# Half of the weight loads of a hybrid decoder layer issued from ScalarE's queue instead of SyncE's

## The chip, the cores and the metric

The kernel runs on all 8 cores of one Trainium2 chip. Each core computes its own part of the tokens and reads all weights for itself from HBM; the cores do not exchange data. The metric is the device time of the slowest core, in microseconds.

## The reference

One inference step of one layer of a decoder trunk. The prompt has 512 tokens of width 2048, and eight further samples bring one token each. Float32 throughout, cut to what the weights are used for:

```python
h = rmsnorm(x, norm1)
z = h @ w_in                                # 2048 -> 3848, split among three mixers
mix = concat(gated_mlp(z), window_attention(z), mlstm(z)) @ w_out    # 2048 -> 2048
x = x + mix
z = rmsnorm(x, norm2) @ w_up                # 2048 -> 11264
zc = conv_b + sum(zp[:, j:j + T] * conv_w[j] for j in range(3))      # causal, over tokens
g, a = split(zc, 2)
x = x + (silu(g) * a) @ w_down              # 5632 -> 2048
```

## The kernel before

Each core owns 64 prompt tokens (with two in front for the convolution) and one sample, 70 columns in the later stages. What dominates is reading the weights: they are packed on the host into 178 **units** of 128 partitions x 2048 float32, 1 MiB (1.0486 MB) each, in the order of use. Units 0 to 29 are `w_in`, 30 to 45 `w_out` (`U_OUT` = 30), and 46 to 177 the feed-forward part (`U_FFN` = 46, `UNITS` = 178): 22 groups of four `w_up` units and two `w_down` units, interleaved so that the convolution and the gate of a group are made while the `w_down` units of the group before are multiplied.

**Splits.** A float32 product is made from three faster ones. ScalarE copies each half unit to a rounded float32r value, the upper split `w_hi` (`hi_half`, L909); VectorE subtracts it from the unit in place, the lower split `low_ring` (L1216); TensorE multiplies the upper split by both parts of the tokens (L572) and the lower by the upper part (L576), 12 matmuls of 512 columns for a unit. After the last matmul of a half, TensorE adds 1 to the semaphore `half_used`.

**Places.** A unit is loaded into one of 13 places in SBUF: five of `ring`, three of `ring_e`, three of `ring_h`, one of `ring_v` and one of `ring_o`. A list made ahead of time (`place_of`, `load_after`) gives each unit the place that comes free first; from unit 49 on this is the place of the unit 13 before. So `ring_v` takes units 33, 46, 59, 72 and so on, and the tile name of a row tells which unit is meant. Each place has a semaphore of its own, which the landing of its load raises by 16.

**Queues.** SyncE issues all loads of units one after another (`load`, L471 waits for the place, L474 issues). ScalarE's program runs the splits in the order of units. After the splits of unit n (`hi(n)`, from unit 36 on in the loop at the end of its block) it does what `ACT_AFTER` lists for n: evacuate and scale a group's product (`z_out`, L1126), copy it after its transposition (`z_in`, L1135), begin the convolution (L1145), SiLU (L1151), the upper split of the gate (L1157). The upper splits have six places, so a split waits for `half_used` to be six halves behind it. VectorE's program has the same order. In the profile, ScalarE's DMA queue is q10 and SyncE's is q1; ScalarE's queue carries `param` (1187 KB, issued at 34 us), smaller inputs and the outputs.

Of the kernel before, what the change touches and what calls it, by code (L numbers as in the profile page):

```python
# [70 lines left out]
U_FFN = U_OUT + KC  # L71
# [3 lines left out]
UNITS = U_FFN + NG * U_GRP  # L75
# [43 lines left out]
def hybrid_layer(nc, io):  # L119
# [185 lines left out]
    def s(name):  # L305

        if name not in sems:
            sems[name] = ctx.enter_context(nc.semaphore(name))
        return sems[name]
# [10 lines left out]
    unit_in = [s(f"unit_in{i}") for i in range(len(raw_places))]  # L320
# [4 lines left out]
    place_of, load_no, load_after = [], [], []  # L325
# [7 lines left out]
    def raw(n):  # L333
        return raw_places[place_of[n]][0]
# [107 lines left out]
    for g in range(NC4):  # L442
        n = U_OUT + 3 * NC4 + g
# [7 lines left out]
    for g in range(NG):  # L451


        n = U_FFN + unit_of("up", g, 3) + (1 if 0 < g < NG - 1 else 0)
# [9 lines left out]

    block = ctx.enter_context(nc.Block())

    @block.sync
    def _(sp):
        def load(u):
            if load_after[u]:  # L470
                sp.wait_ge(s("half_used"), load_after[u])  # L471
            if RAW + RAW_E <= place_of[u] < RAW + RAW_E + RAW_H and load_no[u] == 1:
                sp.wait_ge(s("h_own"), 1)
            sp.dma_start(raw(u), io["units"][u]).then_inc(unit_in[place_of[u]], 16)  # L474

        def load_x(piece):
            a, b = X_PIECES[piece]
            sp.dma_start(x[:, a:b, :], io["x"][:, a:b, :]).then_inc(s(f"x_in{piece}"), 16)

        def load_part(u, a, b):  # L480
            sp.dma_start(raw(u)[:, a:b], io["units"][u, :, a:b]).then_inc(first_in_part[u][PARTS.index((a, b))], 16)

        load_x(0)
        load_part(0, 0, COLS)
        load_x(1)
        load_part(1, 0, COLS)
        load_x(2)
        load_part(0, COLS, HALF)
        load_part(1, COLS, HALF)
        load_x(3)  # L490
        load_part(0, HALF, UNIT)
        load_part(1, HALF, UNIT)
        load_x(4)
        sp.dma_start(first[:], io["first"]).then_inc(s("first_in"), 16)
        for u in range(2, U_OUT + 8):
            load(u)

        sp.wait_ge(s("scores_read"), 8)
        sp.dma_start(x_tok[:], io["x_tok"]).then_inc(s("x_tok_in"), 16)
        for u in range(U_OUT + 8, UNITS):  # L500
            load(u)

    @block.tensor
    def _(pe):
# [393 lines left out]
    def _(act):  # L898
# [6 lines left out]
        def hi_half(n, half):  # L905
            act.wait_ge(*landed(n, half))
            if half_no(n, half) >= SPLITS:
                act.wait_ge(s("half_used"), half_no(n, half) - SPLITS + 1)
            nc.scalar.activation(split_at(n, half)[0], raw(n)[:, half * HALF:(half + 1) * HALF], ACT.Copy).then_inc(s("w_hi"), 1)  # L909
# [7 lines left out]
        def hi(n):  # L917

            hi_half(n, 0)
            hi_half(n, 1)  # L920
# [238 lines left out]
        def root2(_):  # L1159
            act.wait_ge(s("mean2"), 1)  # L1160
            nc.scalar.activation(small[:, 7:8], small[:, 5:6], ACT.Sqrt).then_inc(s("norm2_rooted"), 1)
# [3 lines left out]
        for n in range(U_OUT, UNITS + AFTER):  # L1165
            if U_OUT + 6 <= n < UNITS:
                hi(n)
            for name, g in ACT_AFTER.get(n, ()):
                work[name](g)
        act.wait_ge(s("c_end_read"), 1)  # L1170
# [35 lines left out]
    def _(dve):  # L1206
# [362 lines left out]
        def norm2(_):  # L1569
            dve.wait_ge(s("x_squared"), NC4)  # L1570
            link(nc.vector.tensor_reduce(out=small[:, 4:5], in_=small[:, 0:4], axis=AX_X, op=ADD))
            ts(small[:, 5:6], small[:, 4:5], 1.0 / D, EPS, MULT, ADD).then_inc(s("mean2"), 1)
            dve.wait_ge(s("norm2_rooted"), 1)
            nc.vector.reciprocal(small[:, 6:7], small[:, 7:8]).then_inc(s("rs2"), 1)

            nc.vector.memset(gate[:], 0.0)
# [52 lines left out]
def unit_of(kind, g, i):  # L1629


    if kind == "up":
        return U_GRP * g - (GJ if g else 0) - (GJ if g == NG - 1 else 0) + i
    return (U_GRP * g + 8 if g < NG - 3 else U_GRP * NG - GJ * (NG - g)) + i
# [22 lines left out]
def build_program():  # L1657
    nc = bass.Bass("TRN2", target_bir_lowering=False, dynamic_dma_scratch_size=256)
    shapes = {"units": [UNITS, P, UNIT], "x": [P, KC, XW], "first": [P, FIRST_N], "scale": [P, SCALE_N], "param": [P, PARAM_N], "rows": [4, ROWS_N],
              "bias": [QN, 8, 2, NK], "sinks": [QN, 8, 2], "bias_s": [8, 2, P], "sinks_s": [8, 2], "w_gate": [P, KC, GATE_W],  # L1660
              "x_tok": [NT, D]}
    outs = {"y": [NT, D], "kv_out": [P, 2, NS], "small_out": [P, SMALL_N], "m_out": [4, 2], "tail": [P, FC, 2, 5]}
    io = {n: nc.dram_tensor(n, shape, F32, kind="ExternalInput").ap() for n, shape in shapes.items()}
    io.update({n: nc.dram_tensor(n, shape, F32, kind="ExternalOutput").ap() for n, shape in outs.items()})
    hybrid_layer(nc, io)
    return nc
# [156 lines left out]
```

## Time and profile before

| | |
|---|---|
| Time, median of 3 runs | 657.54 us (654.25 to 715.58) |
| The profiled execution's own time | 657.43 us |
| Its span, slowest core (core 5) | 655.8 us |
| Spans of the eight cores | 647.9 to 655.8 us |
| Busy of the span | TensorE 94%, VectorE 86%, ScalarE 74%, GpSimd 4% |
| DMA | 196.15 MB, mean 299 GB/s |
| DMA queue q1 (SyncE) | 191.81 MB, 86.2% of 16 engines' span |
| DMA queue q10 (ScalarE) | 3.65 MB, 1.9% |

How to read it: the span is from the first to the last instruction of a core. A busy share is an average over stages with different limits, so the tables by stretch of time say more. "DMA share" is the mean busy share of the core's 16 DMA engines, and the GB/s are what they moved. "Us to landing" is the time from the issue of a transfer to its last byte, with all waiting behind earlier transfers in it.

### The profile page before, as it was taken

To read this page: it belongs to the slowest core of one execution; us is meant where nothing else is said; L and a number is where in the kernel's file an instruction comes from. 1 tells how busy PE (TensorE), PEld (TensorE's weight loads), DVE (VectorE), ACT (ScalarE), POOL (GpSimd) and SP (SyncE) were. 2 spreads that over 40 slices of the span, in tenths; PEclk is the share of its full clock that TensorE was granted. 3 is DMA by queue.
4 is the path that set the end of the run, shared out by engine and by line. 5 is a ranking of instruction groups with operands and counts; after the bars stand their busy time and mean duration, and the time that the engine had idled before them with its cause. 6 is when DMAs were issued, how large, how long until landed. Compare 5 with 4: busy or idle time off the path is not lost.

```text
span 655.8 us, 10971 instructions; the slowest of 8 cores (647.9 to 655.8 us)
## 1 busy us (share of the span) xinstructions
PE 617.4 (94%) x3125; PEld 418.4 (64%) x3125; DVE 562.7 (86%) x821; ACT 487.0 (74%) x699; POOL 25.4 (4%) x54
## 2 busy tenths in 40 slices
PE   2999999799999999889999999999999989989896
PEld 2997888598966656446666666666665555555453
DVE  2888886958898979799999999999989988888896
ACT  4862664546579777798888888888888788777773
POOL 0000000001000000000000000000000000000010
PEclk9999999899999999899999999999999999999998
DMA  8982576348899999999999999999999999999982
GB/s 199 350 273 88 174 253 193 144 177 290 282 320 341 333 343 347 342 331 344 338 344 351 330 336 341 340 347 338 334 334 345 341 349 329 331 345 346 335 311 73
DMA packets 28679, 196.15 MB, mean 299 GB/s; under 512 B 3490, under 2 KB 3754, under 8 KB 5446
## 3 DMA queue, kind: packets, MB, share of 16 engines
q1 hardware_dynamic: 27156, 191.81, 86.2%
q10 hardware_dynamic: 1466, 3.65, 1.9%
q8 instruction: 28, 0.46, 0.3%
q14 instruction: 29, 0.24, 0.1%
HBM read 194.14 MB, written 1.30 MB: 298 GB/s over the span
## 4 chain that ended last, share of the span: by engine, by line
PE 71%; DMA 19%; DVE 3%; ACT 3%; issue 2%; SPq 1%; POOL 0%; DVEq 0%; ACTq 0%; POOLq 0%
PE ps L572 33%; PE ps L576 17%; DMA ring_e<-units 10%; DMA ring<-units 7%; PE ps L550 4%; PE ps L547 3%; PE ps L557 2%; PE ps L518 2%; PE ps L555 2%; DMA x<-x 2%; ACT w_hi L909 2%; SPq L474 1%; PE ps L524 1%; PE ps L520 1%; DVE conv L1585 1%
## 5 line engine op out<-in xcount | busy, mean ns | idle before, releaser
L1216 DVE TENSOR_TENSOR low_ring<-ring,w_hi 128x1024 fp32r<-128x1024 f32 x162 | 191.2, 1218 | 22.0 <-ACT w_hi L909 21.4
L909 ACT ACTIVATE w_hi<-ring 128x1024 fp32r<-128x1024 f32 x162 | 164.0, 1051 | 55.9 <-PE ps L557 23.0
L572 PE MATMUL ps<-w_hi,h_hi 128*70 128x512 f32 x352 | 139.0, 395 | 2.3 <-ACT w_hi L909 2.3
L572 PE MATMUL ps<-w_hi,h_lo 128*70 128x512 f32 x352 | 139.0, 395 | 0.0
L1216 DVE TENSOR_TENSOR low_ring_e<-ring_e,w_hi 128x1024 fp32r<-128x1024 f32 x72 | 84.5, 1218 | 9.6 <-ACT w_hi L909 9.6
L1216 DVE TENSOR_TENSOR low_ring_h<-ring_h,w_hi 128x1024 fp32r<-128x1024 f32 x72 | 84.8, 1219 | 8.9 <-ACT w_hi L909 8.9
L909 ACT ACTIVATE w_hi<-ring_e 128x1024 fp32r<-128x1024 f32 x72 | 72.7, 1053 | 16.7 <-DMA ring_e<-units 7.3
L909 ACT ACTIVATE w_hi<-ring_h 128x1024 fp32r<-128x1024 f32 x72 | 72.1, 1049 | 5.8 <-DMA ring_h<-units 3.6
L572 PE MATMUL ps<-w_hi,gate_hi 128*70 128x512 f32 x176 | 70.6, 401 | 4.0 <-DVE gate_lo L1597 2.3
L572 PEld LDWEIGHTS ps<-w_hi,h_hi 128*70 128x70 f32 x352 | 49.3, 140 | 34.9 <-issue 3.6
L572 PEld LDWEIGHTS ps<-w_hi,h_lo 128*70 128x70 f32 x352 | 49.3, 140 | 32.2 <-issue 0.5
L572 PE MATMUL ps<-w_hi,gate_lo 128*70 128x512 f32 x176 | 69.7, 396 | 0.0
L576 PE MATMUL ps<-low_ring,h_hi 128*70 128x512 f32 x132 | 41.1, 393 | 1.4 <-DVE low_ring L1216 1.4
L550 PE MATMUL ps<-h_side,w_hi 128*128 128x396 f32 x160 | 41.8, 346 | 0.2 <-issue 0.2
L1585 DVE SCALAR_TENSOR_TENSOR conv<-zp,param,conv 128x68 f32<-128x68 f32 x176 | 39.1, 283 | 2.4
L572 PEld LDWEIGHTS ps<-w_hi,gate_hi 128*70 128x70 f32 x176 | 24.9, 141 | 19.3 <-issue 5.5
L1199 POOL COPY zp<-param 128x8 f32<-128x8 f32 x22 | 16.9, 770 | 461.8 <-ACT zp L1135 461.8
L572 PEld LDWEIGHTS ps<-w_hi,gate_lo 128*70 128x70 f32 x176 | 24.8, 141 | 14.4 <-issue 0.6
L1145 ACT ACTIVATE conv<-zp,param 128x68 f32<-128x68 f32 x88 | 31.6, 431 | 0.0
L547 PE MATMUL ps<-h_early,w_hi 128*128 128x318 f32 x128 | 29.8, 314 | 0.0
L576 PE MATMUL ps<-low_ring_e,h_hi 128*70 128x512 f32 x92 | 29.2, 399 | 0.6 <-DVE low_ring_e L1216 0.5
L1216 DVE TENSOR_TENSOR low_ring_v<-ring_v,w_hi 128x1024 fp32r<-128x1024 f32 x24 | 28.3, 1219 | 1.7 <-ACT w_hi L909 1.6
(322 smaller groups left out, 1018.4 us busy)
## 6 DMA issues: line engine op xcount, KB each, us to landing
ring<-units SPq DMA_DIRECT2D x81, 1024.0 KB, 15.1
ring_e<-units SPq DMA_DIRECT2D x36, 1024.0 KB, 19.2
ring_h<-units SPq DMA_DIRECT2D x36, 1024.0 KB, 22.3
ring_v<-units SPq DMA_DIRECT2D x12, 1024.0 KB, 22.4
ring_o<-units SPq DMA_DIRECT2D x11, 1024.0 KB, 23.1
x<-x SPq DMA_DIRECT2D x3, 1032.0 KB, 13.4
param<-param ACTq DMA_DIRECT2D x1, 1187.0 KB, 10.1
x<-x SPq DMA_DIRECT2D x2, 516.0 KB, 8.0
```

The costliest lines, as they stand in the source:

```text
L518: pe.matmul(ps[:, bank(u), 0:S0], w, h_early[:, k, i, :], start=(k == 0 and i == 0), stop=False, skip_group_check=True)
L547: pe.matmul(ps[:, bank(u), 0:S0], w, h_early[:, k, part, :], start=(k == 0 and part == 0), stop=False, skip_group_check=True)
L550: pe.matmul(side_out(u)[:, 0:2 * NS], w, h_side[:, k, :, :], start=(k == 0), stop=False, skip_group_check=True)
L555: pe.matmul(ps[:, bank(u), 0:S0], w, h_early[:, k, 0, :], start=False, stop=(k == KC - 1), skip_group_check=True)
L557: mm = pe.matmul(side_out(u)[:, 0:NS], w, h_side[:, k, 0, :], start=False, stop=(k == KC - 1), skip_group_check=True)
L572: pe.matmul(to, tokens(k, part), upper[:, i * cols:(i + 1) * cols], start=(start and part == 0), stop=False, skip_group_check=True)
L576: mm = pe.matmul(to, tokens(k, 0), lower[:, i * cols:(i + 1) * cols], start=False, stop=stop, skip_group_check=True)
L909: nc.scalar.activation(split_at(n, half)[0], raw(n)[:, half * HALF:(half + 1) * HALF], ACT.Copy).then_inc(s("w_hi"), 1)
L1145: nc.scalar.activation(conv[:, g % 2, i, b, :], zp[:, g % 2, i, b, HALO:NT], ACT.Identity, scale=taps[:, GJ * g + b, i, 2:3], bias=taps[:, ...
L1199: nc.gpsimd.tensor_copy(z[:, :, :, QN:QN + 2], conv_state[:, GJ * g:GJ * g + GJ, :, :].rearrange("p b i w -> p i b w"))\
L1216: tt(lower, raw(n)[:, half * HALF:(half + 1) * HALF], upper.bitcast(F32), SUB).then_inc(s("w_lo"), 1)
L1585: o = stt(out=c, in0=zp[:, g % 2, i, b, w:w + ND], scalar=taps[:, GJ * g + b, i, w:w + 1], in1=c, op0=MULT, op1=ADD)
```

## The change

From unit 49 on, each odd unit (65 of them, up to 177) is loaded through ScalarE's queue. ScalarE issues the load of unit n + 10 right behind the upper splits of unit n and ahead of what `ACT_AFTER` lists for n. It waits first for the same count of `half_used` as SyncE did. Even units and all before 49 stay with SyncE, in order. Places, semaphores and all other work are the same.

```diff
+    def by_act(u):
+
+        return u >= U_FFN + 2 and u % 2 == 1
+
     @block.sync
 ...
         for u in range(U_OUT + 8, UNITS):
-            load(u)
+            if not by_act(u):
+                load(u)
 ...
     @block.scalar
 ...
         for n in range(U_OUT, UNITS + AFTER):
             if U_OUT + 6 <= n < UNITS:
                 hi(n)
+            if n + 10 < UNITS and by_act(n + 10):
+                act.wait_ge(s("half_used"), load_after[n + 10])
+                act.dma_start(raw(n + 10), io["units"][n + 10]).then_inc(unit_in[place_of[n + 10]], 16)
             for name, g in ACT_AFTER.get(n, ()):
                 work[name](g)
```

## Rows read from the trace of the kernel before

**Rows 1.** The list of cores: span and mean granted TensorE clock of core 5.

```profile
core 5: 655.8 us, clock 0.992
```

**Rows 2.** The page, busy tenths in 40 slices of 16.4 us: DMA.

```profile
DMA  8982576348899999999999999999999999999982
```

**Rows 3.** Busy table by stretch: PE, PEld, DVE, ACT, POOL, clock, DMA share, GB/s.

```profile
244.00:480.00 236.00, 230.93 (x1042) 140.01 (x1040) 216.22 (x300) 198.77 (x278) 9.56 (x26) 0.99 1.00 340
480.00:640.00 160.00, 149.62 (x663) 87.94 (x661) 138.84 (x199) 125.99 (x175) 11.84 (x18) 1.00 0.98 336
```

**Rows 4.** Timeline of SyncE's queue: start us, took us, line, what it issues.

```profile
230.62 0.33 SPq L474 DMA_DIRECT2D ring_e<-units  x1
...
259.14 0.33 SPq L474 DMA_DIRECT2D ring_v<-units  x1
...
303.19 0.33 SPq L474 DMA_DIRECT2D ring_v<-units  x1
...
449.68 0.33 SPq L474 DMA_DIRECT2D ring_v<-units  x1
...
525.21 2.41 SPq L474 DMA_DIRECT2D ring_v<-units  x1
...
605.88 0.33 SPq L474 DMA_DIRECT2D ring_v<-units  x1
...
608.65 5.84 SPq L474 DMA_DIRECT2D ring<-units  x1
```

**Rows 5.** What SyncE's queue waited for, 303 to 449 us: total us, times, longest.

```profile
SPq L471 <- PE ps L576: 125.9, 52, 2.7
```

**Rows 6.** Issues at 230.62, 449.68, 605.88, 608.65 us: KB, us to landing.

```profile
ring_e<-units SPq DMA_DIRECT2D x1, 1024.0 KB, 13.5
ring_v<-units SPq DMA_DIRECT2D x1, 1024.0 KB, 29.2
ring_v<-units SPq DMA_DIRECT2D x1, 1024.0 KB, 33.9
ring<-units SPq DMA_DIRECT2D x1, 1024.0 KB, 33.6
```

**Rows 7.** Timeline of ScalarE: start us, took us, what, idle time before it.

```profile
230.64 1.06 ACT L909 ACTIVATE w_hi<-ring 128x1024 fp32r<-128x1024 f32 x1 [0.30 <-PE ps L576]
...
259.39 2.00 ACT L909 ACTIVATE w_hi<-ring_e 128x1024 fp32r<-128x1024 f32 x2
...
266.03 3.88 ACT L909 ACTIVATE w_hi<-ring_e 128x1024 fp32r<-128x1024 f32 x4
...
295.25 2.00 ACT L909 ACTIVATE w_hi<-ring_v 128x1024 fp32r<-128x1024 f32 x2
...
527.93 2.02 ACT L909 ACTIVATE w_hi<-ring_e 128x1024 fp32r<-128x1024 f32 x2 [0.51 <-DMA ring_e<-units]
...
628.37 2.00 ACT L909 ACTIVATE w_hi<-ring_o 128x1024 fp32r<-128x1024 f32 x2
...
642.24 1.04 ACT L909 ACTIVATE w_hi<-ring_v 128x1024 fp32r<-128x1024 f32 x1
...
642.64 0.38 ACTq L407 DMA_DIRECT2D small_out<-param  x1
...
644.14 1.99 ACT L909 ACTIVATE w_hi<-ring 128x1024 fp32r<-128x1024 f32 x2
```

**Rows 8.** Busy table, core 5 from 16 and from 34 us, then core 2.

```profile
16.00:30.00 14.00, 14.00 (x91) 14.00 (x91) 11.99 (x22) 12.29 (x25) 0.00 (x0) 1.00 1.00 351
34.00:45.00 11.00, 10.82 (x72) 10.30 (x72) 9.19 (x11) 9.44 (x8) 0.00 (x0) 1.00 0.95 295
36.00:43.00 7.00, 7.00 (x49) 7.00 (x48) 6.04 (x6) 6.39 (x6) 0.00 (x0) 1.00 1.01 321
```

**Rows 9.** DMA queues from 34 to 45 us: packets, MB, share of 16 engines.

```profile
q1 hardware_dynamic: 279, 2.02, 55.1%
q10 hardware_dynamic: 227, 1.22, 39.9%
```

## The prediction

> **What bounds the kernel now.** I read the spans of the cores first. They lie within 8 us of one another, and core 5, the slowest, has 655.8 us at a granted clock of 0.992 [rows 1]. So neither one core nor the clock explains the time. The page's strip of forty slices then shows the DMA digits at 9 from about 195 us to 640 us [rows 2]. The table by stretch puts numbers to it: from 244 to 480 us and from 480 to 640 us the sixteen DMA engines are 1.00 and 0.98 busy at 340 and 336 GB/s, while TensorE has gaps only in the second stretch (149.6 of 160 us busy) [rows 3].
>
> The issue queue of SyncE tells why. Place `ring_v` takes every 13th unit: 59, 72, ... 124, ... 150, ... 176. From 72 (303.19 us) to 124 (449.68 us) 52 units are asked for in 146.49 us, or 2.82 us a unit [rows 4]: SyncE waits there for TensorE to free a place (125.9 us in 52 waits) [rows 5]. A unit is 1.0486 MB, so at 340 GB/s it needs 3.08 us. TensorE eats faster than DMA brings, and the backlog of issued units grows: issue to landing takes 13.5 us at 230 us, 29.2 at 449 and 33.9 at 606 [rows 6]. Late in the run an issue itself takes long, 2.41 us at 525 us and 5.84 at 608 us instead of 0.33 [rows 4], and the splits on ScalarE start when a transfer lands [rows 7]. From there the kernel runs at the pace of DMA. Unit 49 lands at 230.62 + 13.5 = 244.1 us and unit 177 at 608.65 + 33.6 = 642.2 us [rows 4, 6]: 128 units in 398.1 us, 3.11 us each. The DMA engines never pause between, so the landing of the last unit is set by bytes and rate. Behind it lie 13.6 us of splits, matmuls and stores.
>
> **The change part by part.** 65 loads (units 49, 51, ... 177) leave SyncE's queue. The other 64 from 50 on stay.
>
> *The wait.* ScalarE's new wait for the place costs nothing. The upper split of unit n has just waited for `half_used` to reach 2n - 4, which is what the load of unit n + 10 asks for (its place was held by unit n - 3).
>
> *The issue.* 65 issues at 0.38 us (ScalarE's own issue of `small_out` [rows 7]) are 65 x 0.38 = 25 us of its sequencer. They lie beside running activations: the issue at 642.64 us falls inside a split that runs from 642.24 to 643.28 us [rows 7]. ScalarE has 236 - 198.8 = 37.2 us of idle time from 244 to 480 us, where 42 issues (16 us) fall, and 34 us from 480 to 640 us [rows 3]. Were that cover gone, TensorE would reach the DMA wall later, and it has 10.4 us of idle time behind it (160 - 149.6) [rows 3]. I take 0, with 25 us as the upper bound if nothing were hidden. Nothing waits for ScalarE's queue but its own splits, and VectorE and TensorE behind them.
>
> *The later start.* SyncE asks for unit 49 at 230.62 us; the split of unit 39, behind which it now goes, ends at 231.70 us: 1.1 us later [rows 4, 7]. The worst place is the norm: unit 59 was asked for at 259.14 us, and now goes behind the split of unit 49, which ends at 268.0 us, 8.9 us later [rows 4, 7]. It has cover: unit 59 is split only at 295.25 us [rows 7]. The DMA engines keep work too: 13.5 us of backlog is 4.3 units, of which about two can fall away (8.9 us is less than two odd issues). Cost 0.
>
> *What SyncE gains.* Its long issues [rows 4] become short, but they are the mark of a full queue, not a cause: the DMA engines stay at 1.00 meanwhile. Gain 0. The Trainium skill, "DMA: Bandwidth & Descriptors", section "Issuing engines are not separate DMA queues", says the same: issuing from several engines saves only sequencer time. By that rule the rate stays.
>
> *The rate with two queues.* The trace has one stretch where both queues carry large transfers: 34 to 45 us, with `param` on q10. Core 5 moves 295 GB/s there, with DMA 0.95 busy; core 2 has 321 GB/s at 1.01 from 36 to 43 us [rows 8]. `param`'s rows are longer than a unit's and the other queue is short of places there, so these are lower bounds. The upper bound is the best stretch of one queue, 351 GB/s [rows 8]. I take the unchanged 340, since the packets of the units are the same and the engines are already 1.00 busy.
>
> *The order of landing.* Here I see a cost. In that stretch the two queues share the engines' time nearly evenly (55.1% and 39.9%) [rows 9], not in order of issue. One queue lands units in order; two at half rate each need 6.2 us a unit. Unit 49 enters an empty queue while SyncE's holds 13.5 / 3.11 - 1 = 3.3 units, some 3.0 a microsecond later, so odd units overtake. The norm makes ScalarE pause: its split of unit 48 ends at 261.4, that of 49 at 268.0 [rows 7], where two splits are usually 2.8 us apart. That empties its queue for some 4 us, in which SyncE's alone is served. Up to 300 us the engines carry 68 / 3.11 = 21.9 units, and each queue is given 11; I count 10.1 served from ScalarE's and 11.8 from SyncE's, which leaves 0.9 odd and 3.0 + 11 - 11.8 = 2.2 even units. From then both get a unit each 5.63 us and lose one each 6.2 us, so the difference of 1.3 to 1.4 stays and the even units become late first.
>
> At the end it counts. TensorE waits for even units once the time from the freeing of a place to the need for its next unit is all used: thirteen places at 3.11 us are 40.4 us, less some 3.8 us in work leaves 36.6 us, or 5.9 even units at 6.2 us. I carry the counts on: 53 even units are issued between 300 us and the issue of 176, so 2.2 + 53 - 5.9 = 49.3 have been served, and of 52 odd ones 0.9 + 52 - 49.3 = 3.6 are pending; 175 and 177 follow, 5.6. ScalarE's queue runs dry with 0.3 to 0.4 even units left, which then get the whole rate. The last bytes land at 642.2 us as before, but they are those of 176. Unit 174 lands 0.6 x 6.2 + 0.4 x 3.1 = 5.0 us sooner, at 637.2, and 172 at 631.0 us. The split of 172 began at 628.37 us so far, and the span ends 27.4 us behind it [rows 1, 7]: 631.0 + 27.4 = 658.4, or +2.6 us. Lower bound 0: with even queues 176 lands at about 642.2, and its split began at 642.24 us anyway. Upper bound +8: if SyncE keeps its whole lead of 3.3, some 2.3 even units are left and 172 lands at 636.0 us. I take +3.
>
> **Sum.** Profiled execution 657.4 us (span 655.8 and 1.6 around it), which is also the median shown, 657.5. 657.4 + 0 + 0 + 0 + 3 = 660.4 us.
>
> The Trainium skill, "DMA: Bandwidth & Descriptors", section "Queues, rings and completion order", says that each DMA engine alternates between the queue rows that have work, packet by packet. The near even shares agree [rows 9]. If the engines served loads by age instead, the term of 3 us would be 0 and the sum 657.4.
>
> **Rivals.**
> 1. *No overtaking, all hidden.* The queues balance, or the odd loads' later start offsets their lead. Speaking for it: the end has slack, since unit 176 lands at 605.88 + 33.9 = 639.8 us and is split only at 642.24 [rows 4, 6, 7]. Time 657.5 us. Chance 0.15. This is also the case that the change does nothing.
> 2. *Rate up.* Two queues fill bubbles between transfers, towards the 351 GB/s of the best stretch [rows 8]: 2.99 us a unit, 128 x 0.12 = 15.7 us less, with the late even units 657.4 + 3 - 15.7 = 644.7 us; with the 3 us spared, 641.7. Against it: DMA busy 1.00 in both stretches [rows 3]. Chance 0.07.
> 3. *Rate down* (the other side). Each engine alternates between two streams, and reads slow. For it: 321 and 295 GB/s with both queues at work [rows 8]. At 321 a unit takes 3.27 us: 128 x 0.16 = 20 us, so 681 us. It decides (over 2%, with the 3 us) from 10.3 us, that is 3.19 us a unit or 329 GB/s. At 333 GB/s it gives 665. Chance 0.13.
> 4. *ScalarE is held in its issue.* SyncE's issue took 2.4 us at 525 us, with some eleven units pending (33.9 / 3.11) [rows 4, 6]. If that limit is common to both queues, ScalarE needs for two units four splits of 1.05, some 1.1 of other work and 2.4 blocked, 7.7 us against 6.2 of DMA. It would limit itself, since the backlog then falls below the limit; before that some 10 pairs at 1.5 us: 657.4 + 15 = 672 us. Against it: by the counts above at most 5.9 + 3.6 = 9.5 units are pending together. Chance 0.05.
>
> The Trainium skill, same page, section "Specifications", gives about 358 GB/s as HBM's limit per core; by that estimate the second rival could save 128 x (3.11 - 2.93) = 23 us.
>
> **How the numbers follow.** Forecast with its working 0.60: 660.4 us, its own range 656 to 666. The first rival (657.5) joins it inside 2%, as do the milder halves of the others. About 2%, 13 us, is what a measurement of this kernel tells from no change. Faster than 644.4 needs the whole of rival 2: 0.04. Slower than 670.7 needs most of rival 3 or rival 4: 0.13. The same: 0.83. Leaving out the ends of rivals 2 and 3, the range is 650 to 673 us.
>
> **What would show it.** DMA share 0.98 to 1.00 and 336 to 340 GB/s from 244 to 640 us with some 72 MB on q10 in all (65 units and its present 3.65): the rate term is right. Odd units (on q10) taking about 6 us from issue to landing at first and 22 us late, even ones 8 to 14 us more, and splits that wait only for even units late on: the overtaking is right. Splits of the last three even units later by about 3 us: the term at the end. Issues of ScalarE over 1 us would show rival 4; a DMA share under 0.97 between 244 and 600 us, a queue that runs empty, would break the argument altogether. I would be most wrong if the rate with two queues leaves 330 to 350 GB/s.

## The result, and the profile after

| | before | after |
|---|---|---|
| Median of 17 runs each, us | 655.64 | 658.05 |
| Profiled execution, us | 657.43 | 658.05 |
| Spans of the eight cores, us | 647.9 to 655.8, median 650.3 | 647.8 to 656.5, median 652.9 |
| From the last landing of a unit to the end of the span, median of the cores | 12.4 | 15.0 |

The ratio after to before is 1.0042, 95% interval 1.0028 to 1.0056: some 2.75 us slower (1.0042 of 655.64), which is no change by the 2% rule. A few runs of both kernels, up to 715.58 us before and 680.39 after, were disturbed and are left out of the ratio. On the slowest core of the two profiled executions the difference is small (655.8 and 656.5 us), so most of what follows is read on all eight cores.

The list of cores, core 5 (answers to [rows 1]), and the busy table by stretch (to [rows 3]):

```profile
core 5: 656.5 us, clock 0.989
```

```profile
244.00:480.00 236.00, 230.72 (x1039) 139.69 (x1038) 216.16 (x298) 198.21 (x276) 10.79 (x26) 0.99 1.00 340
480.00:640.00 160.00, 151.26 (x671) 89.23 (x669) 139.49 (x199) 126.54 (x177) 10.77 (x18) 1.00 0.98 338
```

The averages have hardly moved: DMA at 1.00 and 0.98, 340 and 338 GB/s (340 and 336 before), TensorE and ScalarE busy within 1.7 us of before. The page's DMA queues for the whole span, and the same list for 500 to 540 us:

```profile
q1 hardware_dynamic: 17796, 123.64, 55.3%
q10 hardware_dynamic: 10826, 71.81, 32.3%
```

```profile
q1 hardware_dynamic: 947, 6.87, 50.0%
q10 hardware_dynamic: 945, 6.94, 49.4%
```

Half of the units from 49 on has moved to q10, and while both queues have work they share the engines evenly. The timeline of the two issue queues near the end (answers to [rows 4]) and, for the same four issues, KB and us to landing (to [rows 6]); they are units 174, 175, 176 and 177:

```profile
600.14 0.33 SPq L478 DMA_DIRECT2D ring_h<-units  x1
...
606.84 0.34 ACTq L1175 DMA_DIRECT2D ring_h<-units  x1
...
607.29 0.33 SPq L478 DMA_DIRECT2D ring_v<-units  x1
...
613.15 0.33 ACTq L1175 DMA_DIRECT2D ring<-units  x1
```

```profile
ring_h<-units SPq DMA_DIRECT2D x1, 1024.0 KB, 34.9
...
ring_h<-units ACTq DMA_DIRECT2D x1, 1024.0 KB, 31.3
...
ring_v<-units SPq DMA_DIRECT2D x1, 1024.0 KB, 32.7
...
ring<-units ACTq DMA_DIRECT2D x1, 1024.0 KB, 28.3
```

From unit 49 on every issue of either engine takes 0.33 to 0.37 us now; the 5.84 us of before are gone and brought next to nothing: over the cores the median of the last landing is 637.6 us, 637.9 before. Landings are issue plus flight: 635.0, 638.1, 640.0 and 641.5 us. On this core the last unit lands at 641.5 us, against 642.2 [rows 4, 6]. What has changed is the distance of the others to it, which shows better over all cores.

The splits of 174 to 177 on ScalarE, core 0, before and then after (timeline, `w_hi<-ring_h` is 174 and then 175, `ring_v` 176, `ring` 177):

```profile
632.10 2.00 ACT L909 ACTIVATE w_hi<-ring_h 128x1024 fp32r<-128x1024 f32 x2
...
637.50 0.32 ACT L1151 ACTIVATE conv<-conv 128x136 f32<-128x136 f32 x1 [2.06 <-DVE conv L1585]
637.73 1.99 ACT L909 ACTIVATE w_hi<-ring_h 128x1024 fp32r<-128x1024 f32 x2
...
641.73 1.99 ACT L909 ACTIVATE w_hi<-ring 128x1024 fp32r<-128x1024 f32 x2
```

```profile
634.11 2.00 ACT L914 ACTIVATE w_hi<-ring_h 128x1024 fp32r<-128x1024 f32 x2
...
639.52 0.32 ACT L1156 ACTIVATE conv<-conv 128x136 f32<-128x136 f32 x1 [2.07 <-DVE conv L1593]
639.74 1.99 ACT L914 ACTIVATE w_hi<-ring_h 128x1024 fp32r<-128x1024 f32 x2
...
643.75 1.99 ACT L914 ACTIVATE w_hi<-ring 128x1024 fp32r<-128x1024 f32 x2
```

On this core the last unit lands at 639.6 us before and 639.3 after, yet each of these steps is 2.0 us later, and the span is 654.3 instead of 651.8 us. The order of the closing chain is the same in both: behind the upper splits of unit 174 ScalarE begins the convolution, VectorE makes its taps, SiLU follows (it waits 2.07 us for them), then the gate, then the matmuls of units 176 and 177. From the split of 174 on, nothing in this chain waits for a transfer. The last 0.4 us of the 2.5 come behind the last matmul (see what stays open).

### The profile page after: what moved, and what is told of

Same layout as the page of the kernel before. It is cut to its first block, busy times and chain, and to the rows that moved or that the text cites. A ratio compares the mean times of both kernels' runs of the same rounds, so it can differ in the third digit from the quotient of the medians.

```text
span 656.5 us, 10971 instructions; the slowest of 8 cores (647.8 to 656.5 us)
## 1 busy us (share of the span) xinstructions
PE 618.8 (94%) x3125; PEld 419.4 (64%) x3125; DVE 562.6 (86%) x821; ACT 486.0 (74%) x699; POOL 25.6 (4%) x54
## 4 chain that ended last, share of the span: by engine, by line
PE 69%; DMA 19%; DVE 4%; ACT 2%; issue 2%; SPq 1%; ACTq 1%; DVEq 0%; POOL 0%; POOLq 0%
PE ps L577 36%; PE ps L581 18%; DMA ring<-units 10%; DMA ring_e<-units 5%; DMA ring_v<-units 5%; PE ps L555 4%; PE ps L552 2%; PE ps L562 2%; ACT w_hi L914 1%; DVE low_ring L1224 1%; PE ps L560 1%; SPq L485 1%; PE ps L877 1%; PE ps L684 1%; SPq L482 1%
## 5 line engine op out<-in xcount | busy, mean ns | idle before, releaser
L1207 POOL COPY zp<-param 128x8 f32<-128x8 f32 x22 | 15.3, 698 | 460.4 <-ACT zp L1140 460.4
L555 PEld LDWEIGHTS ps<-h_side,w_hi 128*128 128x128 f32 x160 | 28.9, 189 | 2.5 <-issue 2.4
```

What stands on the lines that cost most here:

```text
L555: pe.matmul(side_out(u)[:, 0:2 * NS], w, h_side[:, k, :, :], start=(k == 0), stop=False, skip_group_check=True)
L1207: nc.gpsimd.tensor_copy(z[:, :, :, QN:QN + 2], conv_state[:, GJ * g:GJ * g + GJ, :, :].rearrange("p b i w -> p i b w"))\
```

## The experiments

Edits are given against the changed kernel (e6, e9 and e10 against the kernel before). None leaves out a part of the computation. Besides the time, this table is read for each, in us relative to the last landing of a unit on the same core, medians of the eight cores (landing: issue plus us to landing):

| kernel | ratio (95%) | last landing | 174 lands | split of 174 | split of 177 | end of span |
|---|---|---|---|---|---|---|
| before | 1 | 637.9 | -8.0 | -7.4 | +2.3 | +12.4 |
| after | 1.0042 (1.0028 to 1.0056) | 637.6 | -6.8 | -6.1 | +3.6 | +15.0 |
| e1 | 1.0012 (0.999 to 1.0033) | 638.5 | -8.3 | -7.4 | +2.2 | +12.4 |
| e3 | 1.0012 (0.999 to 1.0035) | 637.0 | -8.5 | -8.0 | +1.6 | +12.6 |
| e4 | 1.0037 (1.0014 to 1.006) | 638.3 | -6.1 | -5.7 | +3.9 | +14.7 |
| e2 | 1.0166 (1.0133 to 1.0198) | 637.0 | -2.5 | +3.6 | +13.3 | +23.5 |
| e8 | 1.0067 (1.0044 to 1.009) | 638.5 | -4.4 | -4.2 | +5.4 | +16.9 |
| e6 | 0.9992 (0.9971 to 1.0013) | 638.3 | -8.4 | -8.1 | +0.1 | +12.3 |
| e7 | 1.0055 (1.0038 to 1.0072) | 637.7 | -7.3 | -5.8 | +2.4 | +15.2 |
| e11 | 1.0045 (1.003 to 1.006) | 642.0 | -6.4 | -5.3 | +4.4 | +14.6 |

e11 ran on a chip where the kernel before has a median of 658.35 us, which goes with its later last landing.

**e1, the end by SyncE again.** 58 of the 65 units stay with ScalarE's queue; the last seven odd ones go back.

```diff
-        return u >= U_FFN + 2 and u % 2 == 1
+        return U_FFN + 2 <= u < UNITS - 13 and u % 2 == 1
```

> Odd units 49 to 163 by ScalarE's queue as in the change, but the last seven odd ones (165 to 177) by SyncE's again. Theory L (the price lies in the landing of the last units: two queues at half rate each bring units 175 and 176 1 to 1.5 us nearer to the last byte): the last units land again some 5.0 and 2.5 us before unit 177, 12.4 us lie between the last landing and the end of a core (15.0 with the change), and the ratio to the kernel before is 1.000 (0.998 to 1.002). Rival S (the price is spread over the run: ScalarE's issues and the later start of the odd loads): 58 of 65 issues stay, so some 1.004.

656.24 us against 655.40: 1.0012, and the tail is 12.4 us as before (the interval still touches that of the change, the tails don't: 11.2 to 13.6 us on the eight cores, 13.6 to 15.8 with the change). 89% of ScalarE's issues and of the later starts remain and cost nothing that can be measured; what costs is in the last 13 units. This rests on the tails more than on the ratios, whose intervals overlap.

**e2, only the end by ScalarE.** Seven units.

```diff
-        return u >= U_FFN + 2 and u % 2 == 1
+        return u >= UNITS - 13 and u % 2 == 1
```

> Only the last seven odd units (165 to 177) by ScalarE's queue, all before them by SyncE's. Theory L: the whole price of the change, ratio 1.004 (1.002 to 1.007), with 15 us from the last landing to the end. It may be larger, since ScalarE's queue begins empty while SyncE's holds some ten units, so odd units overtake and the last even ones come last. Rival S: 7 of 65 issues, ratio 1.0005.

666.15 us against 655.40: 1.0166, four times the cost of the whole change. KB and us to landing of unit 166 (by SyncE) and of 167, issued 9 us behind it by ScalarE (core 1):

```profile
ring_e<-units SPq DMA_DIRECT2D x1, 1024.0 KB, 45.0
```

```profile
ring_e<-units ACTq DMA_DIRECT2D x1, 1024.0 KB, 11.7
```

Here is the overtaking that the prediction described, in full: a unit on an empty queue gets half of the engines although some ten units stand in the other, and those are late for it. 167 lands some 24 us ahead of 166, for which the in-order splits wait. The change itself has nothing like it (34.9 and 31.3 us above).

**e3, all units from 49 on by ScalarE.** 129 issues, but one queue.

```diff
-        return u >= U_FFN + 2 and u % 2 == 1
+        return u >= U_FFN + 3
```

> All units from 49 on by ScalarE's queue, odd and even, each behind the splits of the unit ten ahead of it; SyncE's ends with unit 48. One queue, so they land in order. Theory L: no price, ratio 1.000 (0.998 to 1.002), 12.4 us from the last landing to the end. Rival S: twice the issues and all loads later, so 2 x 2.7 us, ratio 1.008.

655.62 us against 655.40: 1.0012. Twice the issues of the change, behind the same splits, and the landings are as far apart as before. The timeline of its ScalarE queue at the end (core 4) shows that the long issue follows the full queue (up to 2.2 us on the eight cores, at no cost that the ratio shows):

```profile
602.55 1.07 ACTq L1175 DMA_DIRECT2D ring_h<-units  x1
606.39 0.34 ACTq L1175 DMA_DIRECT2D ring_h<-units  x1
```

**e4, the even units by ScalarE.**

```diff
-        return u >= U_FFN + 2 and u % 2 == 1
+        return u >= U_FFN + 3 and u % 2 == 0
```

> The even units from 50 on by ScalarE's queue and the odd ones by SyncE's: the change with the parity swapped. Theory L: two queues to the end, so the same price, ratio 1.004 (1.002 to 1.008); unit 176 may land last, and then a little more. Rival S: 1.004 too (64 issues). A third reading, that the odd loads are late because they are asked for later, would show here as even units that land 3.5 us after the odd one and odd units 2.6 us after the even one.

658.84 us against 655.40: 1.0037, tail 14.7 us. The price is the same whichever parity goes to which engine.

**e8, the change from unit 75 on.** Both queues are alternated only once the pause at the norm is over and SyncE's queue holds a backlog.

```diff
-        return u >= U_FFN + 2 and u % 2 == 1
+        return u >= 75 and u % 2 == 1
```

> The change, but from unit 75 on instead of 49, so ScalarE's queue begins behind the norm, on four pending units of SyncE's, and no pause of the loads follows. Theory P (in the change the pause of the loads at the norm, where both queues run low, took away the lead of the odd units, and nothing else would have): the lead of 1 to 3 units stays to the end, even units take 6 to 15 us longer from issue to landing than odd ones throughout, the last even units land with or behind unit 177, 16 to 20 us lie between the last landing and the end, ratio 1.006 to 1.014. Rival (the queues balance by themselves): as the change, 15 us and 1.004.

659.49 us against 654.69: 1.0067, tail 16.9 us. Here the odd units keep a lead, on most cores to the end. KB and us to landing of an odd unit, issued by ScalarE at 541.82 us, and of an even one, issued by SyncE at 535.54 us (core 0):

```profile
ring_e<-units ACTq DMA_DIRECT2D x1, 1024.0 KB, 24.8
```

```profile
ring_e<-units SPq DMA_DIRECT2D x1, 1024.0 KB, 36.4
```

Over units 140 to 167 of all cores an odd unit lands 1.5 us ahead of the even one before it, and ScalarE waits 1.4 us ahead of each even split and never ahead of an odd one. The cores of this one execution differ, and their tails go with the lead: on cores 0, 2, 5 and 7 the odd unit lands 1.6 to 4.8 us ahead and the tail is 17.2 to 17.5 us, on core 3 0.4 us ahead and 16.6; on cores 1, 4 and 6 it lands 0.3 to 0.7 us behind, without a lead, and the tail is 14.8 to 15.9. So the prediction's picture (a lead of the odd units, even ones late, 3 to 4 us at the end) is that of e8, not that of the change.

**e5, six lone units by ScalarE**, far apart, each on an empty queue.

```diff
-        return u >= U_FFN + 2 and u % 2 == 1
+        return u in (61, 81, 101, 121, 141, 161)
```

> Six single units (61, 81, 101, 121, 141, 161) by ScalarE's queue, all others by SyncE's. It measures how long one unit takes from issue to landing on an empty queue while SyncE's holds 3, 4, 7, 8, 10 and 10 units. If the engines share evenly by packet whatever is pending: about 6.2 us plus a fixed part, the same 10 to 12 us for all six (11.3 us was measured for unit 49 in the changed kernel). If they serve by age: 13 to 33 us, as their neighbours. In one look the time is that of the kernel before within 1%.

One execution: 653.88 us beside 654.69, no ratio. KB and us to landing on core 1, unit 141 (ScalarE) and its neighbour:

```profile
ring_e<-units ACTq DMA_DIRECT2D x1, 1024.0 KB, 11.5
```

```profile
ring_e<-units SPq DMA_DIRECT2D x1, 1024.0 KB, 34.3
```

On this core the six take 10.8 to 12.0 us wherever SyncE's backlog stands (neighbours 12.8 to 36 us); on all cores 10.7 to 13.1. That is nearly twice the 6.2 us that half of the rate gives, and the prediction used 6.2. The packets of unit 141 (core 1, issued at 497.57 us) tell where the rest goes. The list of DMA queues from 497.6 to 501.3 us, then from 501.5 to 507.5:

```profile
q1 hardware_dynamic: 178, 1.30, 104.4%
```

```profile
q1 hardware_dynamic: 138, 1.00, 52.7%
q10 hardware_dynamic: 126, 1.02, 47.5%
```

For the first 3.9 us q10 moves nothing; then it has half of the engines and is served in about 6 us, as predicted. Over the six units on all cores the first packet starts 3.4 to 4.4 us behind the issue (median 3.8), the packets take 6.2 to 8.0 us (6.9), and the landing follows the last of them by 0.5 to 2.3 us (0.7). What the prediction left out is the time before the first packet and behind the last.

**e6 and e7, SiLU of the last group one unit later**, in the kernel before and in the changed one, so that the split of 175 goes ahead of it.

```diff
-        last = 1 if g == NG - 1 else 0
+        last = 0
```

> The kernel before, with the last group's SiLU and gate one unit later in the programs of ScalarE and VectorE (last = 0), so the splits of unit 175 no longer wait for the convolution of the last group. Between the last landing and the end lies a chain that begins with that wait (unit 175 landed 4.95 us before unit 177 and was split only 1.7 us before it). If the chain sets the end: the splits of 175 to 177 come 1 to 2 us sooner, 11 us instead of 12.4 behind the last landing, ratio 0.998 (0.996 to 0.999). If the last gate comes too late instead, 1.000 or above.

> The same move of the last SiLU and gate in the changed kernel. If the change costs its 2.6 us because the later landing of 175 and 176 pushes the chain behind them, the move gives part of it back: 13 us instead of 15.0 behind the last landing, ratio to the kernel before 1.001 (0.999 to 1.003). If it is the last bytes themselves, nothing moves: 1.004.

e6 0.9992, e7 1.0055. The split of 175 begins at -4.8 instead of -1.7 us (e7: -2.6), the one of 177 at +0.1 instead of +2.3, and the end stays at +12.3 (15.2). Core 0, TensorE's last wait of over 1 us, in the kernel before and then in e6:

```profile
638.91 0.43 PE L572 MATMUL ps<-w_hi,gate_hi 128*70 128x512 f32 x1 [1.77 <-ACT w_hi L909]
```

```profile
633.42 0.43 PE L572 MATMUL ps<-w_hi,gate_hi 128*70 128x512 f32 x1 [1.88 <-DVE gate_lo L1597]
```

Before, TensorE waits for the split of 175, which stands behind SiLU; in e6 that wait is gone and it waits as long for the lower part of the gate (on seven of the eight cores, and on seven in e7), which is ready 2.0 us behind the last landing before and 2.2 in e6. So the move takes away one stop and runs into the next, and does not show by itself that the splits of 175 to 177 are harmless. What it does show is that both stops hang on taps, SiLU and gate, which begin behind the split of 174, and that the landings of 175 to 177 are not what TensorE last waits for.

**e11, only 177 by SyncE**, with the rest as in the change.

```diff
-        return u >= U_FFN + 2 and u % 2 == 1
+        return U_FFN + 2 <= u < UNITS - 1 and u % 2 == 1
```

> The change, but unit 177, the last one, by SyncE's queue behind unit 176; 175 is the last on ScalarE's. Theory L in its narrow form (only the sharing among the very last units counts: unit 177 is not half done when 176 lands): ScalarE's queue runs dry with unit 175, then 176 and 177 land 2.5 us apart at the whole rate, the splits of 175 to 177 stand as in the kernel before, 12.4 to 13 us lie behind the last landing, ratio 1.000 to 1.002. If the price were made earlier and only seen at the end (disorder among the last ten units), one unit moved does not undo it: 14 to 15 us and 1.003 to 1.004.

661.95 us against 658.35: 1.0045, tail 14.6. Units 176 and 177 land 2.5 us apart again, as before the change, and nothing is won. The distance that counts lies ahead of them (174 lands at -6.4, its split begins at -5.3); this falls against the narrow form of my theory, in which 177 alone, sharing the engines with 176, carried the price.

**e9 and e10, each unit in two halves of 512 KB**, on both queues (e9) or both on SyncE's (e10).

```diff
 ...
+            sp.dma_start(raw(u)[:, 0:HALF], io["units"][u, :, 0:HALF]).then_inc(unit_in[place_of[u]], 16)
+            sp.dma_start(raw(u)[:, HALF:UNIT], io["units"][u, :, HALF:UNIT]).then_inc(unit_in[place_of[u]], 16)
```

(e10, from unit 49 on; in e9 the second line is ScalarE's, behind the splits of the unit ten ahead. In both, a split waits until both halves have landed.)

> Every unit from 49 on is loaded in two transfers of 512 KB: its first half by SyncE's queue, its second by ScalarE's behind the splits of the unit ten ahead of it. Both queues carry half of all bytes to the end, as in the change, but they work on the same unit. Theory H (the change costs because two units instead of one are under way at any time, so at equal bytes each unit is complete half a unit, 1.5 us, later): here one unit is under way, the last units land 5.0, 2.5 and 0 us before the last byte again, 12.4 to 13 us lie behind it, ratio 1.000 (0.998 to 1.002). Rival (two queues at work to the end cost by themselves, or half of each load asked for later does): 15 us and 1.004.

> The control: the same two transfers of 512 KB a unit, both by SyncE's queue. It shows what transfers of 4096 bytes a partition cost by themselves. If nothing: 340 GB/s from 244 to 640 us and ratio 1.000 (0.998 to 1.002); if smaller packets cost the rate, over 1.004, and the other kernel is to be read against this one.

e9 693.37 us against 655.54 (1.0579, 1.0544 to 1.0614), e10 668.61 (1.0208, 1.019 to 1.0226). They were to keep one unit under way at a time on two queues, but the halves have rows of 4 KB and not of 8 KB, and that costs by itself (e10). Busy table of e10, its slowest core:

```profile
244.00:480.00 236.00, 225.89 (x1007) 134.68 (x1006) 211.03 (x292) 192.07 (x266) 10.86 (x24) 0.99 1.00 331
```

331 GB/s with the engines at 1.00: the last landing is 13.3 us later (median 651.2 us) and the tail only 1.0 longer, beside the 13.6 us of its ratio. It is the packets that are slower: from 244 to 480 us a packet of 4 KB holds its DMA engine for 197 ns on average, one of 8 KB in the kernel before for 383, so two small ones take 11 ns more than a large one. In e9 the halves by two queues do worse still. Busy table of core 0, whose last unit lands at 667.3 us:

```profile
640.00:660.00 20.00, 18.97 (x85) 10.96 (x83) 18.18 (x31) 16.88 (x24) 2.36 (x2) 1.00 0.47 169
660.00:680.00 20.00, 16.64 (x73) 9.50 (x72) 17.78 (x27) 12.44 (x19) 0.90 (x2) 1.00 0.11 40
```

More than half of the DMA engines' time is idle while units are still missing: the first and the last of the 32 completions of a unit's two halves lie 18 to 33 us apart (median 25) from 640 us on. So e9 does not test what it was made for, and whether two queues would be free of cost with one unit under way is open.

## Why the prediction came out as it did

The time was 658.05 us (range 650 to 673, forecast 660.4), the change +2.75 us where +3 was predicted. Most steps hold; the step that carried the number did not hold as it was put, and that the number is so close is luck in good part.

**Wait, issue and later start: 0, right.** 65 issues at 0.33 to 0.37 us, none longer. e1 keeps 58 of them, e3 has 129, and both are at 1.0012 with intervals that reach below 1. The upper bound of 25 us was far off.

**What SyncE gains: 0, right.** Its issues from unit 50 on fell from up to 5.84 us [rows 4] to 0.33 us with the DMA share unchanged and the last landing at most some tenths earlier. The long issue is the mark of a full queue, and e3 moves it to ScalarE (1.07 us).

**Rate: unchanged, right.** 340 and 338 GB/s; rivals 2 and 3 are out. The rule in the Trainium skill, "DMA: Bandwidth & Descriptors", section "Issuing engines are not separate DMA queues", that a second issuing engine saves sequencer time only, agrees with these numbers. The alternation between queue rows, packet by packet, that its section "Queues, rings and completion order" states goes with the even shares of 50.0 and 49.4%. The 321 and 295 GB/s that spoke for rival 3 were not seen again outside the stretch with `param`.

**ScalarE held in its issue (rival 4): no.** With both queues at work each holds half of the backlog, and no issue is long.

**Order of landing: +3, and this step failed in its mechanism.** What it had right is that two queues serve two units at once, that the last byte comes at the same time, and that the price is paid at the end. What it had wrong is the lead of the odd units. At its beginning it is there: KB and us to landing of 49 (ScalarE) and of 50 (SyncE, issued 2.7 us behind it), core 5:

```profile
ring_e<-units ACTq DMA_DIRECT2D x1, 1024.0 KB, 11.3
```

```profile
ring_e<-units SPq DMA_DIRECT2D x1, 1024.0 KB, 17.1
```

Unit 49 (issued at 232.18 us) lands at 243.5 us, ahead of 48 at 246.0. But 11.3 us is not 6.2 (see e5 for the missing 5 us), so the lead was smaller, and the pause at the norm took all of it, where my count kept 1.3 to 1.4 units: both queues ran down to one to three units. There, at 273.69 (SyncE, unit 62) and 274.42 us (ScalarE, unit 61):

```profile
ring_e<-units SPq DMA_DIRECT2D x1, 1024.0 KB, 10.4
```

```profile
ring_e<-units ACTq DMA_DIRECT2D x1, 1024.0 KB, 10.3
```

Both land within 0.7 us of each other, 284.1 and 284.7. A few neighbours still swap up to unit 66; from there on units land in order on every core. Late flights are 30.8 us for odd and 33.8 for even units (means over units 140 to 167, all cores), where 22 and 36.6 were predicted. ScalarE waits for the odd ones (1.0 us ahead of each split, 0.27 ahead of even ones), not for the even ones, and 176 does not land last: 177 does, 1.5 us behind it. The prediction's own sign, splits of the last three even units some 3 us later, was not seen: relative to the last landing the splits of 172, 174 and 176 begin 1.3 us later each.

**What costs instead.** In one queue a unit has all engines until it is complete; in two, a unit is complete when its partner in the other queue is about half served. Seen back from the last byte, which does not move, the units before it are each some half a unit nearer to the end: 174 lands at -6.8 instead of -8.0 us, 175 at -3.5 instead of -5.0, 176 at -1.5 instead of -2.5. Half of the 2.47 us at which the last units follow each other is 1.2. ScalarE idles for the last time over 0.25 us ahead of the split of 171 (170 on one core of the changed kernel), mostly for its landing; core 5, before and then after:

```profile
625.12 2.01 ACT L909 ACTIVATE w_hi<-ring 128x1024 fp32r<-128x1024 f32 x2 [1.21 <-DMA ring<-units]
```

```profile
625.57 2.01 ACT L914 ACTIVATE w_hi<-ring 128x1024 fp32r<-128x1024 f32 x2 [1.01 <-DMA ring<-units]
```

Unit 171 lands at -15.7 instead of -17.0 us. The splits of 172 to 174 follow with 0 to 0.2 us of idle time among them, so the landing of 174 itself is hardly waited for; the closing chain starts with its split, and that is 1.3 us later because 171 is. e1 and e3 (one queue at the end) remove it, e4 keeps it with the parity swapped, e8 and e2 raise it with the lead that I had predicted. Across the kernels the time follows the tail: +2.6 us in the tail and +2.75 by the ratio here, +2.3 and +2.4 in e4, +4.5 and +4.4 in e8, +11.0 and +10.9 in e2 (+0.2 and +0.8 in e3, +2.7 and +3.6 in e7, so to within 1 us).

**What stays open.** The later start of the chain explains 1.3 of the 2.6 us. From the split of 174 to the end a core takes 19.8 us before and 20.7 after (medians of the cores; 19.8 in e1 and e11, 20.2 in e3, 20.3 in e4), and the traces show two parts of that. The first is 0.4 us: from the last matmul to the end of the span it is 3.8 to 4.1 us on every core before and 4.2 to 4.4 after. It is 4.2 to 4.4 in e3 and 4.4 in e7 too, but 4.0 at the median in e1, e2, e4, e8 and e11, so it does not go with the order of landing; what makes it is open. The second is the clock. On four of the eight cores of the changed kernel (one before) a stretch of 3.4 us at the lower level of the clock, 1.2 GHz, falls into the end, as in the busy table of core 6 (its 0.57 is the mean of 4 us):

```profile
641.00:645.00 4.00, 4.00 (x12) 2.23 (x11) 4.00 (x5) 3.30 (x4) 0.00 (x0) 0.57 0.23 87
```

TensorE was busy through it, and for 3.0 of the 5 us before it. On those cores the last matmuls end 7.3 to 7.7 us behind the start of the split of 177, against 6.1 elsewhere, which is 0.6 us in the median. But such a stretch stands on 1, 3, 4, 3 and 5 cores of e1, e3, e4, e11 and e8, so it does not go with the tail, and I can't say whether the change brings it or one execution shows it by chance. So about 1.3 of the 2.75 us are traced to the order of landing, where the prediction put all 3 there. That half a unit is the mechanism is argued from distances, from e1 to e4 and from the cores of e8; the run that should have isolated it, e9, was spoilt by its row size.

**The chances.** The same within 2% at 0.83 came true. The first rival (no overtaking, nothing lost, 657.5) was nearer to the picture in the trace than its 0.15 says: it has no overtaking either, but it has the loss.

## What to carry to other kernels

Where DMA is the bound and all its engines are busy, as here, a second issuing queue brings no rate, and freeing an engine from the long issues of a full queue wins nothing. It does change the order of landing: with an in-order consumer the last transfers should go through one queue (the last 13 units in e1; the last one alone, e11, is not enough), and a queue that is empty must not be given every other transfer while the other holds a backlog (e2: seven units, +1.7%; e8). Judge such an edit by the distance of the last few landings to the last byte, and by the step at which the closing chain begins and the last transfer that it waited for, not by when the last transfer lands.

## What the runs showed that was not expected

**A lone unit on an empty queue takes about 11 us** beside a loaded one (e5, 10.7 to 13.1 on all cores): 3.4 to 4.4 us before its first packet, then its share of the engines for 6.2 to 8.0 us, then 0.5 to 2.3 us to the landing.

**The 16 DMA engines drift apart.** The first and the last of a unit's 16 completions lie 1.0 to 3.5 us apart at 200 us (median 1.9) and 5.1 to 8.5 us at 600 us (7.3) in the kernel before. So the last landings wait for engines that lag: in the kernel before, the busy table of core 5,

```profile
630.00:640.00 10.00, 9.51 (x44) 5.37 (x42) 9.45 (x19) 7.19 (x14) 0.92 (x2) 1.00 0.75 266
640.00:650.00 10.00, 8.47 (x30) 4.80 (x31) 7.42 (x8) 6.13 (x8) 0.00 (x0) 0.83 0.16 60
```

has a quarter of the engines' time idle ahead of the last landing at 642.2 us, and the last units come 2.47 us apart rather than 3.11.

**Rows of 4 KB move 331 GB/s, rows of 8 KB 340**, both with the engines at 1.00 (e10; 197 ns for a packet of 4 KB, 383 for one of 8 KB): 2.1% of the time of this kernel.
